# Keys, values and memory with tokens stationary, four heads at a time; x1's stage reordered

## The chip, the cores and the metric

One Trainium2 chip; the same program runs on 8 cores, each with data of its own. The metric is the device time in microseconds of the slowest core. Each core streams all the layer's weights: 208 tiles of 128 x 2048 float32 (1.0486 MB).

## The reference, cut

```
z = rmsnorm(x, g_attn) @ w_in                 # w_in is 2048 x 4608
q_a, k_a, v_a, q_m, x_b, g_b = split(z)       # 1024 x3, 512 x3
q_a, k_a = rmsnorm per head                   # 8 heads of 128
o_a = band attention over own + 8 past chunks # bias by distance
o_m = attention of q_m (normed) over 256 memory tokens
      # k, v = rmsnorm(mem) @ w_mem_kv, k normed per head, 4 heads
o_b = rg_lru(causal_dwconv(x_b)) * gelu(g_b)
x1 = x + concat(o_a, o_m, o_b) @ w_out
up = causal_dwconv(rmsnorm(x1) @ w_up)        # 2048 x 12288
y = x1 + (gelu(gate) * val) @ w_down          # 6144 x 2048
```
There are 512 prompt tokens and 32 tokens of a continuing stream with 128 cached keys and values.

## The kernel before

**Precision.** Every product is made of three in float32r: x_high by w_high, x_low by w_high, x_high by w_low. So each weight tile arrives in a raw place (`w_raw`), ScalarE copies it to `w_high` (L989) and VectorE writes raw minus high over the raw place (`w_low`, L1294). This pair is called the tile's split here. ScalarE has 2 high buffers up to the out stage (RAW_X = 4 raw places) and 4 behind it (RAW_F = 13 raw places, in the order RAW_TURN, on room that earlier stages leave).

**Stages.** Each core makes keys and values of 512 slots and answers for its own last 72 rows. Sixteen row blocks of 128 (k = 0..15) make up the depth of 2048. In the profiled run:
- 14 to 82.4 us: eight memory units (4 heads of k, 4 of v), one tile each: the weight block 128x128 is stationary and 256 memory tokens stream (`columns_unit`: L815 x_high, L816 x_low, L821 w_low). `mem_h`, `mem_l` (L1454, VectorE) are made first. The sums of the squares run beside it: of memory by GpSimd, of x by VectorE (`x_sum`, L1302 to 1305, on squares that ScalarE writes, 1024 columns at a time). GpSimd then multiplies x by its gain (L630, eight times 128x1024), and ScalarE makes `x_h` from it.
- to 135.2: sixteen row tiles (q_m, g_b, q_a twice; `rows_unit`: L862, L863, L867): the 72 own rows are stationary, 512 weight columns stream. Beside them GpSimd makes `x_l` = x - x_h (L637, 16 times) for the 440 foreign slots; VectorE makes that of the own 72.
- to 195.3: four x_b units with the recurrence and the memory heads' attention. The first waits, block by block, for every `x_h` and `x_l`.
- to 402.8: for each of 8 heads a key unit and a value unit, the weight block stationary, 512 tokens streaming. A key unit comes out as head dimension by token. Its norm over the head dimension is a matmul with a matrix of 1/128 (`norm_mean`, L682), ScalarE's root and a reciprocal of 128x512 on VectorE (`norm_unit`, L1348, 1356). A value unit is turned to token by dimension by four transposes (`turn_unit`, L772). Head h's scores, softmax and values follow inside the next units (L733; L1389 scales the probabilities). `last_units` (L839 to 847) interleaves the last two units. L1093 is an activation of the recurrence that reads PSUM.
- to 455.4: the out projection, 16 tiles, each with 12 matmuls of 72 stationary rows by 512 (`gather`, L880 to 897).
- 455.4 to 465: x1. VectorE adds (L1542), TensorE turns, ScalarE squares (L1199) and copies `x1_h` (L1204) by turns, VectorE makes `x1_l` (L1546).
- to the end: the feed-forward, 13 rounds over 12 groups, each of 4 value, 4 gate and 4 down tiles (`up_tile`: L943, L944, L948; `gather` for down).

**Order.** Nothing is planned at run time: each engine's program lists its instructions by hand, with semaphores between. SyncE's `load(c)` (L514) issues a tile's DMA when the place's earlier user is done (`tile_used`), so the stream runs ahead by the number of raw places. Small loads stand on the same queue: gates `rg`, cached memory keys and values, masks (1.9 MB) come right behind tile 7. `beside(u, n)` puts the small TensorE jobs between products.

## Time and profile before

| | |
|---|---|
| median of 3 runs | 886.56 us (886.03 to 887.48) |
| profiled run | 885.3 us, its span 883.5 (core 5, the slowest; cores 876.8 to 883.5) |
| TensorE matmul busy | 835.9 us, 95% |
| VectorE | 698.4 us, 79% |
| ScalarE | 576.5 us, 65% |
| GpSimd | 125.9 us, 14% |
| DMA | 229.56 MB, mean 260 GB/s |

Times count from the span's start. PE is TensorE's matmuls, PEld its weight loads, DVE VectorE, ACT ScalarE, POOL GpSimd, SP SyncE; L12 is line 12. "<-" behind a duration names what ended the idle time before. A stretch in which an engine's busy time equals the wall time is bounded by it; busy shares averaged over the span say little here, as the stages have different limits. PEclk is the granted TensorE clock as a share of full speed.

### The profile page before, as it was taken

How to read it: one execution, taken by the hardware profiler on the slowest of the kernel's cores; microseconds unless marked ns; L12 is line 12 of the kernel's file. 1: busy time of each engine (PE TensorE's matmuls, PEld its weight loads, DVE VectorE, ACT ScalarE, POOL GpSimd, SP SyncE). 2: the span in 40 equal slices, each digit the busy share in tenths (PEclk: the TensorE clock that was granted, in tenths of full speed). 3: DMA queues.
4: the chain of work that ended last, by engine and by line, in shares of the span. 5: the costliest groups of instructions: out<-in, count | busy, mean ns of one | idle time of the engine just before them, and what ended most of it. 6: DMA issues, size and time to landing. Idle time of an engine off the chain costs nothing.

```text
span 883.5 us, 10190 instructions; the slowest of 8 cores (876.8 to 883.5 us)
## 1 busy us (share of the span) xinstructions
PE 835.9 (95%) x3878; PEld 569.6 (64%) x3878; DVE 698.4 (79%) x760; ACT 576.5 (65%) x634; POOL 125.9 (14%) x117
## 2 busy tenths in 40 slices
PE   2898999899999999999998999999999999999988
PEld 1897547677787777886555566666666666555554
DVE  4897998778445544528879899999999998988988
ACT  6464795686323342425777878778778777777774
POOL 4744874101110111200000000000000000000000
PEclk9998999999999999999999999999999999999999
DMA  8884998222322332988899999999999999999994
GB/s 261 266 281 158 329 317 216 80 85 73 113 74 98 103 113 66 295 297 292 286 327 312 330 344 345 338 330 347 342 340 327 346 348 337 333 343 349 336 336 180
DMA packets 34796, 229.56 MB, mean 260 GB/s; under 512 B 4836, under 2 KB 5372, under 8 KB 8052
## 3 DMA queue, kind: packets, MB, share of 16 engines
q1 hardware_dynamic: 32364, 223.97, 74.6%
q0 software_dynamic: 2384, 4.94, 2.6%
q8 instruction: 31, 0.51, 0.2%
q14 instruction: 17, 0.14, 0.1%
HBM read 227.37 MB, written 3.00 MB: 261 GB/s over the span
## 4 chain that ended last, share of the span: by engine, by line
PE 65%; DVE 16%; DMA 9%; ACT 6%; issue 3%; SPq 0%; ACTq 0%; DVEq 0%
DMA w_raw<-in_w_down 7%; PE part L815 7%; PE part L816 7%; DVE w_low L1294 7%; PE part L821 7%; PE mean L893 4%; PE part L893 4%; PE score_pair L948 4%; PE score_pair L944 4%; PE score_pair L943 4%; PE turned_bank L948 3%; ACT w_high L989 3%; PE turned_bank L944 3%; PE turned_bank L943 3%; PE mean L897 2%
## 5 line engine op out<-in xcount | busy, mean ns | idle before, releaser
L1294 DVE TENSOR_TENSOR w_low<-w_raw,w_high 128x2048 fp32r<-128x2048 f32 x204 | 470.6, 2324 | 61.7 <-ACT w_high L989 59.3
L989 ACT CAST w_high<-w_raw 128x2048 fp32r<-128x2048 f32 x204 | 383.6, 1906 | 74.4 <-PE part L821 25.1
L815 PE MATMUL part<-x_h,w_high 128*128 128x512 f32 x288 | 120.5, 418 | 0.0
L816 PE MATMUL part<-x_l,w_high 128*128 128x512 f32 x288 | 112.9, 392 | 0.0
L943 PE MATMUL turned_bank<-w_high,x_h 128*72 128x512 f32 x192 | 75.8, 395 | 1.3 <-ACT w_high L989 1.2
L943 PE MATMUL score_pair<-w_high,x_h 128*72 128x512 f32 x192 | 76.0, 396 | 0.0
L944 PE MATMUL score_pair<-w_high,x_l 128*72 128x512 f32 x192 | 75.6, 394 | 0.0
L944 PE MATMUL turned_bank<-w_high,x_l 128*72 128x512 f32 x192 | 75.6, 394 | 0.0
L821 PE MATMUL part<-x_h,w_low 128*128 128x512 f32 x288 | 72.4, 398 | 0.0
L815 PEld LDWEIGHTS part<-x_h,w_high 128*128 128x128 f32 x288 | 54.5, 189 | 15.0 <-issue 4.1
L664 POOL DMA_DIRECT2D out_f_conv<-f_last x1 | 0.5, 546 | 444.7 <-ACT f_last L1232 444.7
L816 PEld LDWEIGHTS part<-x_l,w_high 128*128 128x128 f32 x288 | 54.4, 189 | 14.6 <-issue 3.9
L1224 ACT ACTIVATE conv<-up,par_f 128x70 f32<-128x70 f32 x96 | 35.2, 438 | 40.4 <-DVE up L1566 40.4
L821 PEld LDWEIGHTS part<-x_h,w_low 128*128 128x128 f32 x288 | 52.5, 188 | 10.1
L815 PE MATMUL part<-mem_h,w_high 128*128 128x256 f32 x128 | 36.7, 319 | 20.1 <-ACT w_high L989 14.0
L948 PE MATMUL turned_bank<-w_low,x_h 128*72 128x512 f32 x192 | 52.6, 396 | 1.4 <-DVE w_low L1294 1.4
L948 PE MATMUL score_pair<-w_low,x_h 128*72 128x512 f32 x192 | 52.5, 395 | 0.6 <-DVE w_low L1294 0.5
L1063 ACT ACTIVATE prob<-prob,row 72x640 f32<-72x640 f32 (+1 forms) x12 | 9.6, 799 | 64.7 <-DVE row L1383 64.6
L637 POOL TENSOR_TENSOR x_l<-x,x_h 128x440 fp32r<-128x440 f32 x16 | 43.2, 2714 | 20.9 <-ACT x_h L1011 20.9
L1576 DVE SCALAR_TENSOR_TENSOR conv<-up,par_f,conv 128x70 f32<-128x70 f32 x192 | 43.0, 287 | 2.5 <-ACT conv L1224 1.6
L815 PEld LDWEIGHTS part<-mem_h,w_high 128*128 128x128 f32 x128 | 27.5, 215 | 21.7 <-issue 18.5
L948 PEld LDWEIGHTS turned_bank<-w_low,x_h 128*72 128x72 f32 x192 | 26.6, 141 | 20.8 <-DVE w_low L1294 4.6
(253 smaller groups left out, 1317.6 us busy)
## 6 DMA issues: line engine op xcount, KB each, us to landing
w_raw<-in_w_up SPq DMA_DIRECT2D x96, 1024.0 KB, 18.8
w_raw<-in_w_down SPq DMA_DIRECT2D x48, 1024.0 KB, 24.7
w_raw<-in_w_in SPq DMA_DIRECT2D x20, 1024.0 KB, 5.0
w_raw<-in_w_wide SPq DMA_DIRECT2D x16, 1024.0 KB, 6.6
w_raw<-in_w_out SPq DMA_DIRECT2D x16, 1024.0 KB, 9.9
w_raw<-in_w_mem SPq DMA_DIRECT2D x8, 1024.0 KB, 10.4
x<-in_xT SPq DMA_DIRECT2D x4, 1024.0 KB, 16.4
mem<-in_memT SPq DMA_DIRECT2D x4, 512.0 KB, 11.6
```

What stands on the lines that cost most here:

```text
L637: nc.gpsimd.tensor_tensor(x_l[:, k, 0:OWN_AT], x[:, k, 0:OWN_AT], x_h[:, k, 0:OWN_AT].bitcast(F32), ALU.subtract).then_inc(x_low, 1)
L815: mm(out, w_h[:, w], high[:, k, :], start=k == 0, stop=False)
L816: mm(out, w_h[:, w], low[:, k, :], start=False, stop=False)
L821: ins = mm(out, w_l[:, k * P:(k + 1) * P], high[:, k, :], start=False, stop=k == KT - 1)
L893: mm(acc[n][0:ROWS, :], rows, high_of(c)[:, n * WIDE:(n + 1) * WIDE], start=first and rows is high, stop=False)
L943: mm(out, x1_h[:, k, :], high_of(c)[:, w], start=k == 0, stop=False)
L944: mm(out, x1_l[:, k, :], high_of(c)[:, w], start=False, stop=False)
L948: ins = mm(out, x1_h[:, k, :], low_of(c)[:, w], start=False, stop=k == KT - 1)
L989: nc.scalar.copy(high_of(c)[:], raw_of(c)[:]).then_inc(tile_high, 1)
L1224: ins = nc.scalar.activation(conv[:, which, i, :], up[:, which, i, 0:OUT], ACT.Identity, bias=col_f("conv_f_b", t), scale=col_f("conv_f_w" ...
L1294: vec.tensor_tensor(low_of(c)[:], raw_of(c)[:], high_of(c)[:].bitcast(F32), ALU.subtract).then_inc(tile_low, 1)
L1576: ins = vec.scalar_tensor_tensor(conv[:, which, i, :], up[:, which, i, k:k + OUT], col_f("conv_f_w", k * 2 * FT + t), conv[:, which, i, :] ...
```

## The change

- **Units.** The memory's eight units become `v_m` and `k_m`, four wide tiles each: 128 memory tokens are stationary (two blocks), 512 weight columns (four heads) stream. The eight key and eight value units become two groups of `k_a` and `v_a`, each with four wide tiles and four token blocks, summed in four PSUM banks. `wide_tile` replaces `columns_unit` there and `rows_unit`; x_b keeps its form. Their tiles, and the row tiles', come from `w_wide`.
- **Norms.** x's root per token becomes a factor of ScalarE's copy out of PSUM. Values then lie as they are wanted and are no longer turned. Keys are squared by ScalarE per token block, reduced and scaled by VectorE (16 scalings of 128 columns a group), and then turned by TensorE (`turn_keys`) through the bank of the means; ScalarE copies them out with their gain. A group's fourth token block is normed inside the next value unit, and the memory's keys inside q_m.
- **Front.** Sums of memory squares and of x squares both run on VectorE, each over whole 2-block squares, by adds of 512 or 1024 columns. The own rows get buffers of their own (`own_h`, `own_l`, four operations of four blocks each), so GpSimd's `x_l` covers all 512 slots. The first weight tile arrives and is copied in four pieces. The gates, the memory cache and the masks are loaded behind tile 23.
- **Attention.** The four heads of a key/value group follow one another inside value tiles 1 to 3 and the next key tiles; the last of them run in the out stage.
- **x1 and places.** RAW_F falls from 13 to 12. ScalarE's split of the second up tile stands behind x1's first copies, that of the third behind all copies, the squares behind it, and the fourth's behind x1's root. VectorE's splits stand between the `x1_l` groups.

```diff
+UNITS = ([("v_m", 0, G4), ("k_m", 0, G4), ("q_m", 0, G4), ("g_b", 0, G4), ("q_a", 0, G4), ("q_a", 1, G4)]
+         + [("x_b", j, 1) for j in range(RT)]
+         + [(kind, g, G4) for g in range(HG) for kind in ("k_a", "v_a")] + [("out", 0, KT)])
 U = {(kind, i): u for u, (kind, i, _) in enumerate(UNITS)}
 U_OUT = U["out", 0]
...
-RAW_F, HIGH_F = 13, 4
-IN_MEM, IN_X_LOW, IN_GATES, IN_OPEN, IN_ROWS = (4, 5), (6, 7), 8, (9, 11, 12), 10
-RAW_TURN = list(IN_MEM) + [IN_GATES, *IN_OPEN, IN_ROWS, 0, 1] + list(IN_X_LOW) + [2, 3]
-QUARTER = KT // 4
+RAW_F, HIGH_F = 12, 4
+IN_MEM, IN_X, IN_GATES, IN_ROWS, IN_OPEN = (4, 5), (6, 7, 8), 9, 10, (11, )
+RAW_TURN = list(IN_MEM) + [*IN_OPEN, IN_ROWS, 0, IN_GATES, IN_X[0], 1, IN_X[1], IN_X[2], 2, 3]
...
-                sp.dma_start(par[:, 0:PAR_FIRST], params[:, 0:PAR_FIRST]).then_inc(params_in, 16)
...
+                load_memory(0)
+                for n in range(FIRST_PIECES):
+                    some = slice(n * WIDE, (n + 1) * WIDE)
+                    sp.dma_start(raw_of(0)[:, some], source(0)[:, some]).then_inc(first_in[n], 16)
+                for g in range(1, KT // G4):
+                    load_memory(g)
+                    load(g)
                 sp.dma_start(par[:, PAR_FIRST:], params[:, PAR_FIRST:]).then_inc(params_rest_in, 16)
...
+                    load(RAW_X + g)
                     sp.dma_start(x[:, some, :], xT[:, some, :]).then_inc(x_in[g], 16)
-                    if g < 2:
-                        load(3 + g)
-                for c in range(RAW_X + 1, 2 * RAW_X):
+                for c in range(2 * RAW_X, FIRST_TILE[U["x_b", 0]]):
                     load(c)
                 sp.dma_start(rg[:], rg_w).then_inc(rg_in, 16)
                 sp.dma_start(mem_k[:, :, N_MEM:], cache_mkT).then_inc(mem_k_in, 16)
                 sp.dma_start(mem_v[:, MT:, :], cache_mv).then_inc(mem_v_in, 16)
+                sp.dma_start(masked_m[:], mask_m).then_inc(masks_in, 16)
                 sp.dma_start(mask[:], mask_a).then_inc(masks_in, 16)
-                sp.dma_start(masked_m[:], mask_m).then_inc(masks_in, 16)
-                for c in range(2 * RAW_X, TILES_1):
+                for c in range(FIRST_TILE[U["x_b", 0]], TILES_1):
                     load(c)
...
+                    if c == FIRST_IN[2]:
                         sp.dma_start(x_raw[:], x_own).then_inc(own_in, 16)
...
+                def turn_keys(u, t):
+                    pe.wait_ge(keys_normed, KEY[u, t] + 1)
+                    begin_mean((u, t))
+                    for h in range(TILES_4):
+                        ins = nc.tensor.transpose(mean_bank[:, h * P:(h + 1) * P], z_tok[:, key_slot(u, t), h * P:(h + 1) * P],
+                                                  eye(P))
+                    ins.then_inc(mean_ready, 1)
...
+                    if kind == "v_a":
+                        if n == 0 and sixth >= 3:
+                            turn_keys(u - 1, sixth - 3)
+                        if (n, sixth) == (1, 0):
+                            turn_keys(u - 1, 3)
+                        if n >= 1 and sixth == 2:
+                            scores(HM + TILES_4 * i + n - 1)
+                        if n >= 2 and sixth == 0:
+                            turn_probs(HM + TILES_4 * i + n - 2)
...
+                def wide_tile(u, n):
...
+                    tokens, last = token_tiles(u), n == G4 - 1
...
+                    def high_products(t):
+                        for i in range(G4):
+                            product(t, i, high, high_of(c), start=n == 0 and i == 0)
+                            product(t, i, low, high_of(c))
+                    def low_products(t):
+                        for i in range(G4):
+                            ins = product(t, i, high, low_of(c), stop=last and i == G4 - 1)
+                        return ins
...
+                    beside(u, n, 0)
+                    pe.wait_ge(tile_high, high_count(c))
+                    if kind == "v_m":
+                        pe.wait_ge(mem_low, G4 * (n + 1))
+                    if kind == "q_m":
+                        pe.wait_ge(own_low, n + 1)
+                    if last:
+                        pe.wait_ge(tile_low, high_count(c))
+                        for t in range(tokens):
+                            if t:
+                                beside(u, n, t + 1)
+                            high_products(t)
+                            ins = low_products(t)
+                            ins.then_inc(tile_used if t == tokens - 1 else sum_ready, 1)
+                        return
+                    for t in range(tokens):
+                        if n == 0:
+                            begin_sum(u, t)
+                        if t:
+                            beside(u, n, t)
+                        high_products(t)
+                    pe.wait_ge(tile_low, high_count(c))
+                    for t in range(tokens):
+                        if tokens == 4 and t % 2 == 0:
+                            beside(u, n, 4 + t // 2)
+                        ins = low_products(t)
+                    ins.then_inc(tile_used, 1)
...
+                    if c == TILES_X + 2:
+                        act.wait_ge(tile_used, FIRST_TILE[LAST_V] + 1)
+                    elif c == TILES_X + 3:
+                        act.wait_ge(tile_used, FIRST_TILE[LAST_V] + 3)
                     elif HIGH_BEFORE[c] is not None:
                         act.wait_ge(tile_used, HIGH_BEFORE[c] + 1)
                     nc.scalar.copy(high_of(c)[:], raw_of(c)[:]).then_inc(tile_high, 1)
...
+                def copy_sum_keys(u, t):
+                    kind, g, _ = UNITS[u]
+                    wait_sum(act, u, t)
...
+                    nc.scalar.mul(z_tok[:, key_slot(u, t), :], sum_bank(u, t)[:], factor).then_inc(sum_read[bank_of(u, t)], 1)
+                def square_keys(u, t):
+                    act.wait_ge(sum_read[bank_of(u, t)], BANK_USE[u, t] + 1)
+                    if KEY[u, t]:
+                        act.wait_ge(keys_reduced, KEY[u, t])
+                    nc.scalar.activation(z_sq[:], z_tok[:, key_slot(u, t), :], ACT.Square).then_inc(keys_squared, 1)
...
+                def root_keys(u):
+                    n = token_tiles(u)
+                    act.wait_ge(keys_reduced, KEY[u, n - 1] + 1)
+                    nc.scalar.activation(k_inv[:, 0:n, :], k_inv[:, 0:n, :], ACT.Sqrt, bias=eps[:], scale=1.0 / P
+                                         ).then_inc(keys_rooted, 1)
...
+                def copy_keys(u, t):
+                    kind, g, _ = UNITS[u]
...
+                    nc.scalar.mul(out, src, gain).then_inc(mean_read, 1)
...
+                    if kind == "v_a" and n == 0:
+                        copy_sum_keys(u - 1, 3)
+                        square_keys(u - 1, 3)
+                    if kind == "v_a" and n == 1:
+                        copy_keys(u - 1, 3)
...
+                    split(c + 1)
...
+                    if kind == "k_a" and n == 3:
+                        copy_sum_keys(u, 0)
+                        copy_sum_keys(u, 1)
+                        square_keys(u, 0)
+                        if g:
+                            copy_values(HM + 3)
+                        copy_sum_keys(u, 2)
+                        square_keys(u, 1)
+                        square_keys(u, 2)
+                    if kind == "v_a":
+                        if n == 0:
+                            root_keys(u - 1)
+                            for t in range(3):
+                                copy_keys(u - 1, t)
...
+                copy_sum_values(LAST_V, 3)
+                for n in range(1, AHEAD):
                     split(TILES_X + n)
-                norm_square(LAST_K)
-                for n in range(KT):
+                for n in range(KT - 1):
                     split(TILES_X + n + AHEAD)
...
+                for n in range(4):
+                    act.wait_ge(x1_turned, n + 1)
+                    for i in range(TILES_4):
+                        k = TILES_4 * n + i
+                        nc.scalar.mul(x1_h[:, k, :], x1_banks[n][:, i * ROWS:(i + 1) * ROWS], col("g_ffn", k)
+                                      ).then_inc(x1_high, 1)
+                    if n == 0:
+                        split(TILES_1 + 1)
+                split(TILES_1 + AHEAD)
                 for n in range(4):
                     act.wait_ge(x1_ready, n + 1)
                     if n:
                         act.wait_ge(x1_squared, n)
                     nc.scalar.activation(up_rows[:, 0, :], x1[:, n * WIDE:(n + 1) * WIDE], ACT.Square,
...
-                        if c and not hurry:
+                        if c and c > TILES_1 and not hurry:
                             split(c + AHEAD)
...
+                def add_x(s):
                     dve.wait_ge(squared, KT // 2 + s + 1)
-                    some = [squares[:, s % 2, n * SLOTS:(n + 1) * SLOTS] for n in range(2)]
-                    if s == 0:
-                        vec.tensor_tensor(x_sum[:], some[0], some[1], ALU.add).then_inc(x_reduced, 1)
-                    else:
-                        link(vec.tensor_tensor(x_sum[:], x_sum[:], some[0], ALU.add))
-                        vec.tensor_tensor(x_sum[:], x_sum[:], some[1], ALU.add).then_inc(x_reduced, 1)
-                    dve.wait_ge(x_reduced, s + 1)
+                    if s > 1:
+                        dve.wait_ge(x_reduced, s)
+                    before = squares[:, 0, :] if s == 1 else x_sums[:]
...
+                def low_own(g):
+                    some = slice(g * G4, (g + 1) * G4)
+                    dve.wait_ge(own_high, g + 1)
+                    vec.tensor_tensor(own_l[:, some, :], x[:, some, OWN_AT:], own_h[:, some, :].bitcast(F32), ALU.subtract
+                                      ).then_inc(own_low, 1)
...
+                def reduce_keys(u, t):
+                    dve.wait_ge(keys_squared, KEY[u, t] + 1)
+                    vec.tensor_reduce(k_inv[:, t, :], heads(z_sq[:]), AX.X, ALU.add).then_inc(keys_reduced, 1)
+                def norm_keys(u):
+                    n = token_tiles(u)
+                    dve.wait_ge(keys_rooted, K_UNITS.index(u) + 1)
+                    link(vec.reciprocal(k_inv[:, 0:n, :], k_inv[:, 0:n, :]))
+                    for t in range(n):
+                        for h in range(TILES_4):
+                            some = z_tok[:, key_slot(u, t), h * P:(h + 1) * P]
+                            ins = vec.tensor_scalar(some, some, k_inv[:, t, h:h + 1], None, ALU.mult)
+                        ins.then_inc(keys_normed, 1)
...
+                    if kind == "v_a" and n == 0:
+                        if g:
+                            low_values(HM + 3)
+                        reduce_keys(u - 1, 3)
+                    if kind == "k_a" and g and n:
+                        low_values(HM + n - 1)
+                    split(c + 1)
...
+                    if kind == "k_a" and n == 3:
+                        for t in range(3):
+                            reduce_keys(u, t)
+                    if kind == "v_a":
+                        if n == 0:
+                            norm_keys(u - 1)
+                        else:
+                            logits(job + n - 1)
+                            probs(job + n - 1)
...
+                for n in range(1, AHEAD):
+                    split(TILES_X + n)
+                for n in range(KT - 2):
                     split(TILES_X + n + AHEAD)
...
                     n, i = k // TILES_4, k % TILES_4
+                    if n and i == 0:
+                        split(TILES_1 + n - 1)
                     dve.wait_ge(x1_high, TILES_4 * (n + 1))
                     vec.scalar_tensor_tensor(x1_l[:, k, :], x1_banks[n][:, i * ROWS:(i + 1) * ROWS], col("g_ffn", k),
                                              x1_h[:, k, :].bitcast(F32), ALU.mult, ALU.subtract).then_inc(x1_low, 1)
```

## Rows read from the trace of the kernel before

**Rows 1.** Busy time by stage; columns as the header line has them.
```profile
core 5: us, PE busy (x) PEld busy (x) DVE busy (x) ACT busy (x) POOL busy (x), PEclk, DMA share, GB/s
...
31.40:82.40 51.00, 47.29 (x358) 45.88 (x357) 45.71 (x41) 26.00 (x26) 24.76 (x20) 0.93 0.70 225
82.40:135.20 52.80, 48.93 (x207) 26.82 (x208) 48.03 (x32) 44.74 (x46) 40.05 (x15) 1.00 0.91 306
...
195.30:402.80 207.50, 206.87 (x962) 164.83 (x961) 106.70 (x130) 81.92 (x100) 31.36 (x44) 1.00 0.42 141
402.80:455.40 52.60, 50.34 (x218) 30.15 (x216) 46.05 (x31) 34.88 (x25) 1.08 (x2) 0.97 0.90 306
455.40:480.00 24.60, 21.39 (x105) 13.12 (x105) 19.84 (x29) 22.43 (x35) 0.00 (x0) 1.00 0.88 312
...
500.00:770.00 270.00, 270.00 (x1214) 166.05 (x1211) 253.76 (x272) 214.95 (x223) 0.00 (x0) 1.00 1.00 340
770.00:883.50 113.50, 103.29 (x446) 59.04 (x444) 97.70 (x106) 79.73 (x83) 0.55 (x1) 1.00 0.90 309
```

**Rows 2.** VectorE's groups, 31.4 to 82.4: busy us, mean ns | idle before.
```profile
L1294 DVE TENSOR_TENSOR w_low<-w_raw,w_high 128x2048 fp32r<-128x2048 f32 x7 | 16.9, 2415 | 0.6 <-ACT w_high L989 0.6
...
L1348 DVE RECIPROCAL z_work<-z_work 128x256 f32<-128x256 f32 x4 | 7.0, 1750 | 0.5 <-ACT z_work L1030 0.5
```

**Rows 3.** VectorE's tile splits, 82.4 to 135.2.
```profile
L1294 DVE TENSOR_TENSOR w_low<-w_raw,w_high 128x2048 fp32r<-128x2048 f32 x16 | 41.0, 2568 | 4.6 <-ACT w_high L989 4.3
```

**Rows 4.** Timelines of GpSimd and VectorE: start us, duration us.
```profile
59.78 5.92 POOL L630 TENSOR_TENSOR x<-x,par 128x1024 f32<-128x1024 f32 x2 [2.56 <-ACT squares L1006]
...
61.56 2.38 DVE L1304 TENSOR_TENSOR x_sum<-x_sum,squares 128x512 f32<-128x512 f32 x1
63.98 2.27 DVE L1305 TENSOR_TENSOR x_sum<-x_sum,squares 128x512 f32<-128x512 f32 x1
```

**Rows 5.** Groups of the whole span, shapes kept apart.
```profile
L989 ACT CAST w_high<-w_raw 128x2048 fp32r<-128x2048 f32 x204 | 383.6, 1906 | 74.4 <-PE part L821 25.1 <-DMA w_raw<-in_w_up 20.9 <-DMA w_raw<-in_w_down 10.8
...
L1093 ACT ACTIVATE rec<-mean,par 128x512 f32<-128x512 f32 x8 | 5.5, 691 | 3.9 <-PE mean L702 3.9
...
L1363 DVE TENSOR_REDUCE rows_inv<-z_rows_sq 72x4 f32<-72x512 f32 x3 | 2.0, 671 | 0.0
...
L1389 DVE TENSOR_SCALAR prob<-prob,row 72x512 f32<-72x512 f32 x4 | 1.9, 483 | 0.1
```

**Rows 6.** Single lines: shortest/median/longest ns, first and last start.
```profile
L1454 DVE SCALAR_TENSOR_TENSOR mem_l<-mem,par,mem_h x16: 470/484/1493, 9.9 to 27.8; 128x256 fp32r<-128x256 f32 x16
...
L637 POOL TENSOR_TENSOR x_l<-x,x_h x16: 1132/2779/5230, 86.2 to 137.3; 128x440 fp32r<-128x440 f32 x16
...
L1304 DVE TENSOR_TENSOR x_sum<-x_sum,squares x7: 683/691/2383, 45.2 to 74.7; 128x512 f32<-128x512 f32 x7
```

**Rows 7.** TensorE's timeline, memory units and the first x_b unit.
```profile
42.14 2.26 PE L821 MATMUL part<-mem_h,w_low 128*128 128x256 f32 x16
...
80.24 2.15 PE L821 MATMUL part<-mem_h,w_low 128*128 128x256 f32 x16
...
146.48 1.02 PE L733 MATMUL score_pair<-mem_k,q 128*72 128x512 f32 x2
```

**Rows 8.** TensorE's timeline in a value unit behind a key unit.
```profile
214.73 1.13 PE L682 MATMUL mean<-z_work,mean_head 128*128 128x512 f32 x2 [0.38 <-ACT z_work L1025]
...
219.36 3.79 PE L821 MATMUL part<-x_h,w_low 128*128 128x512 f32 x16
```

**Rows 9.** Timeline behind x1, both engines; in brackets the idle time before.
```profile
463.43 9.14 ACT L989 CAST w_high<-w_raw 128x2048 fp32r<-128x2048 f32 x5 [0.42 <-DVE x_sums L1553]
...
465.39 0.45 PE L943 MATMUL turned_bank<-w_high,x_h 128*72 128x512 f32 x1 [1.24 <-ACT w_high L989]
```

**Rows 10.** The chain that ended last: start us, duration us, what.
```profile
555.07 0.94 PE turned_bank L948 x4
...
588.95 0.92 PE turned_bank L948 x4
...
744.94 31.98 DMA w_raw<-in_w_down
```

More of the change, by code:

```diff
@@ L108 @@
-MEAN = {what: n for n, what in enumerate(MEANS)}
-LAST_K = U["k_a", HA - 1]
-assert MEANS[-1] == LAST_K and LAST_K == U_OUT - 2
-TURNS = ([("rows", u) for u, (kind, _, _) in enumerate(UNITS) if kind in BY_ROW]
-         + [(what, a) for a in range(JOBS) for what in ("probs", "values")])
-TURN = {what: n for n, what in enumerate(TURNS)}
-def width_of(u):
-    kind = UNITS[u][0]
-    return WIDE if kind in BY_ROW else N_MEM if kind in ("mem_k", "mem_v") else SLOTS
-def turn_tiles(u):
-    return width_of(u) // P if UNITS[u][0] in TURNED else 0
@@ L814, in columns_unit @@
                         w = slice(k * P, (k + 1) * P)
-                        mm(out, w_h[:, w], high[:, k, :], start=k == 0, stop=False)
-                        mm(out, w_h[:, w], low[:, k, :], start=False, stop=False)
-                    pe.wait_ge(tile_low, c + 1)
+                        mm(out, w_h[:, w], x_h[:, k, :], start=k == 0, stop=False)
+                        mm(out, w_h[:, w], x_l[:, k, :], start=False, stop=False)
+                    pe.wait_ge(tile_low, high_count(c))
                     for k in range(KT):
@@ L1459, in _ @@
-                for u in range(U_OUT - 1):
-                    tiles = next_tiles(u)
-                    j = u - 1 - U["x_b", 0]
-                    if u == 1:
-                        dve.wait_ge(mean_read, MEAN["mem"] + 1)
-                        link(vec.reciprocal(mem_rstd[:], mem_rstd[:]))
-                    if u == U["q_m", 0] + 1:
+                for s in range(2):
+                    low_memory(s)
+                    split_piece(2 * s)
+                    split_piece(2 * s + 1)
@@ L1487, in _ @@
[L1487 to L1498 removed]
+                        logits(j)
@@ L1499, in _ @@
+                    if u - 1 in NORMED_ROWS and (n == 1 or UNITS[u][0] == "x_b"):
                         rows_norm(u - 1)
```

986 lines of the change are left out of this document (523 added, 463 removed).

## The prediction

> **What bounds the kernel now.** I read the busy times by stage first, then the groups of VectorE by stage, then the timeline where two engines meet, then the chain of waits for the end.
>
> The stages [rows 1] show three regimes. From 31.4 to 135.2 us (memory units, then the sixteen row tiles) VectorE is busy 45.7 of 51.0 and 48.0 of 52.8 us: it bounds. TensorE is busy there too, but in short matmuls that wait for splits. From 195.3 to 402.8 (keys and values) TensorE is busy 206.9 of 207.5 us and VectorE half of it: TensorE bounds alone, and nothing taken from another engine counts. In the feed-forward TensorE has no gap until 770, but DMA has none either: 340 GB/s at a share of 1.00. One group of twelve weight tiles takes 588.95 - 555.07 = 33.88 us [rows 10], and 12 x 1.0486 MB in that time is 371 GB/s. So TensorE eats tiles faster than they come, out of a lead built up before, and at 745 a tile takes 32 us to land [rows 10]: the lead is gone. After 770 TensorE is busy 103.3 of 113.5 us [rows 1]. **The end is set by DMA**: by when its stream last ran dry (about 460 to 478, while x1 was made; share 0.88 from 455 to 480) plus the tiles still to come at 3.08 us each. Ahead of that point every load is released by a used tile, so what TensorE gains before x1 moves the stream as well. A gain after it doesn't count, while a place less, or a delay in the first up tiles, does.
>
> **Part 1, memory units.** Before, eight units of 48 matmuls over 256 columns; from the third's last products at 42.14 to the eighth's at 80.24 a unit takes 7.6 us, and these end at 82.4, where the first row tile starts [rows 7]. After, eight wide tiles of 24 matmuls over 512 columns: at 16 in 3.63 us (3.79 less the last one's tail [rows 8]) that is 5.45 us a tile. Square, mean and root over tokens go, and with them VectorE's reciprocals (1.75 us each [rows 2], four, and one like them for the memory's own root). GpSimd's seven sums of memory squares move to VectorE.
> VectorE's list up to the third own split, which releases q_m: 16 mem_l at 0.48 [rows 6] = 7.7; nine tile splits at 2.29 = 20.6 (2.4 with disturbance [rows 2]); sums of memory squares 7 x 0.69 + 0.4 = 5.2; of x squares 7 x 1.25 + 0.69 = 9.4 (two adds at 0.69, less one start); own splits 1.4; small ones 0.3. Together 44.6. It can start at about 12 (an estimate: today 10, now behind the first square). ScalarE's split of tile c+1 waits for tile c-1, since there are two high buffers; I allow 6 us of VectorE idle for it. That gives 63, with GpSimd out of the way.
> GpSimd isn't: it multiplies x by its gain in this same stretch. In the timeline two such multiplies stand from 59.78 to 65.70, and the VectorE add that takes 0.69 alone [rows 6] takes 2.38 beside them [rows 4]. The two adds and two multiplies end at 66.25, 4.7 us after VectorE's split: less 2 x 0.69, a multiply holds VectorE off for 1.65 us. Today half of the eight fall beside a reciprocal, which isn't slowed; the reciprocals are gone. Eight times 1.65 is 13.2, so the bounds are 63 and 76. I take **70**, half hidden in the idle time: 12.4 us earlier than 82.4.
> The Trainium skill ("SBUF — State Buffer", section "SBUF: two separate sides") says that VectorE and GpSimd lock a shared port pair for a whole instruction, VectorE also when it reads two SBUF inputs against a GpSimd operation that reads SBUF. By that rule, this trace agrees with 0.69 against 2.38. Taken at its full word it is the second rival.
>
> **Part 2, row tiles.** 52.8 us for sixteen today. VectorE gains two key reductions (0.67 [rows 5]) and eight scalings of 128 columns (0.15 to 0.48, taken as 0.27, nearest to 0.48 for 512 columns [rows 5] with a fixed part) and loses two mem_v copies and most of the own split: +1.5. The splits run at 2.57 instead of 2.29 beside GpSimd's x_l [rows 3], which grows from 440 to 512 columns: +0.7. ScalarE (44.7 busy [rows 1]) gains four copies out of PSUM at 0.69 [rows 5], two squares, wider x_h copies and three roots, and loses 1.0: +5.8, so 50.5 of 52.8: it has next to no slack. The last tile of a unit now waits for its low half before its high products. I take **57** (bounds 51 and 61).
> The moved loads (gates, memory cache, masks, 1.9 MB) now stand on SP's queue right ahead of the first x_b tile: 1.9 MB at 340 GB/s is 5.6 us, of which about 2 come through (0 to 4). x_b starts at 70 + 57 + 2 = 129 against 135.2: **-6.2** (bounds -21 and +6).
>
> **Part 3, x_b, keys, values, out.** The x_b chain keeps its work: 0. Keys and values keep 768 matmuls of 128x512. 40 transposes of v become 40 of k: 0. The means go: two matmuls each, 1.13 us busy, some 0.87 on the engine [rows 8], seven in this stage: -6.1. Three of the last heads' value products and one turn move to out: -3.4. New is a wait at each seam from keys to values: copy 0.69, square 0.63, ScalarE's next split 1.91 [rows 5], VectorE's next split 2.29, then reciprocal and four scalings 1.3, together 6.9 us, where TensorE asks after three blocks of eight matmuls, 5.4 us: 1.5 each, +3.0. Behind that wait stand the last token block and all low products. Sum -6.5. The out stage: 192 matmuls at 0.231 = 44.3, and with its turns, scores and values 50.1; with 2 us of waits 52.1 against 52.6: -0.5. Part: **-7.0** (-11 to -2, the seam waits absent or doubled).
>
> **Part 4, x1 and the lead.** Today ScalarE squares and copies by turns, then splits from 463.43, and TensorE stands 1.24 us for it [rows 9]. After: four copies 1.0, split 1.9, twelve copies 2.9, split 1.9, squares 3.3, table and root 1.6, and only behind x1's factors the split of the fourth up tile: start at about 469.3 on today's clock. TensorE would ask at 467.6: the fourth tile ends at 474.3 instead of 471.4 or so, **+2.7** after a slightly earlier first add. And raw places fall from 13 to 12: **+3.1**, one tile at 3.08, as the stream ran full of places in the out stage both times (share 0.90 [rows 1]). Neither is bought back, as DMA is late afterwards. +5.8 (1 to 9).
>
> **Sum**, against the profiled execution (span 883.5, run 885.3): -6.2 - 7.0 + 5.8 = -7.4: span 876.1, run 877.9. The median of the runs shown is 886.56, so the forecast is **879.2**; its own range 873 to 885.
>
> **Rivals.**
> *The front gains in full* (0.25). For it: half of today's multiplies cost VectorE nothing, and GpSimd may fit into VectorE's new idle time. Then x_b starts at 63 + 53 + 1 = 117: -18.2 - 7.0 + 5.8 = -19.4: 867.2.
> *The port is held throughout* (0.12). Each multiply and each x_l adds its whole time to VectorE's: 76, and for the rows 46.0 of VectorE's own plus 16 x 0.83 (half of 1.65) = 59: x_b at 76 + 59 + 2 = 137. +1.8 - 7.0 + 5.8 = +0.6: 887.2, no change. That is the port rule of the Trainium skill's page "SBUF — State Buffer" at full weight. Against it: 16 x_l today cost 4.5 us on the splits, not 13.
> *GpSimd's own chain becomes the bound* (0.12). Its x_l now waits for x_h and the own split, is 16% wider, and x_b's first unit waits for every one, as today. It runs 1.1 to 5.2 us, median 2.8 [rows 6]; starting at 71, with 16 at the upper end, it ends at 154, and the first x_b unit at 158 against today's 146.5 [rows 7]: +11.5 - 7.0 + 5.8 = +10.3: 896.9. It decides over the forecast from a mean of 4.1 us, and is slower than today from 4.6. Against it: the median is 2.8, and today's last x_l starts at 137.3 [rows 6], seven microseconds ahead of its use.
> That keeps 0.51 for the forecast.
>
> **Range and chances.** 865 to 888: it takes in the first two rivals, and leaves out the third and a front that gains all while the seams cost nothing. A difference of 0.2% (1.8 us) is about what a measurement of this kernel can tell. Faster: 0.51 + 0.25 = 0.76; the same: 0.12; slower: 0.12.
>
> **What would show it.** q_m's first tile near 70 and x_b's first near 129; adds of x squares at 1.3 to 3 us beside GpSimd. Two TensorE stops of 1 to 2 us in the first value tiles. Keys and values some 201 us long. The fourth up tile waiting for ScalarE. DMA idle for some 6 us more around x1 than today, and a last landing 7 us earlier. Wrong, if the first row tile starts before 64 or after 76, if x_b waits for x_l, or if the seams stand for more than 3 us.

## The result: slower by 0.4%, and the profile after

The changed kernel takes 890.16 us (median of 10 runs, 888.50 and up), the one before 886.01 (885.32 to 887.59): ratio 1.0039, interval 1.0031 to 1.0048. The forecast was 879.2, faster with a chance of 0.76. The profiled run's span is 886.6 us against 883.5. In one of the ten runs (964.8 us) one die had a clock of 0.83 and its cores took some 70 us longer; such runs, which the kernel before has too, are left out of every ratio, and on a chip where each run is like that the other die's cores are compared.

Busy time by stage after the change, columns as in [rows 1]; the stages are memory, row tiles, x_b, keys and values, out, x1 with the first up tiles, and two stretches of the feed-forward:

```profile
core 6: us, PE busy (x) PEld busy (x) DVE busy (x) ACT busy (x) POOL busy (x), PEclk, DMA share, GB/s
31.40:72.47 41.07, 32.79 (x128) 26.05 (x126) 34.00 (x19) 24.03 (x23) 24.97 (x8) 0.86 0.76 262
72.47:139.91 67.44, 55.56 (x224) 32.86 (x224) 50.82 (x41) 45.08 (x49) 36.49 (x15) 0.90 0.77 250
139.91:198.97 59.06, 57.79 (x251) 43.98 (x252) 43.93 (x73) 40.11 (x51) 11.03 (x10) 0.97 0.42 119
198.97:399.30 200.33, 197.30 (x918) 158.99 (x917) 76.15 (x133) 76.93 (x100) 18.57 (x21) 1.00 0.41 142
399.30:451.72 52.42, 50.41 (x240) 32.59 (x239) 36.12 (x26) 33.21 (x29) 0.77 (x1) 0.97 0.84 280
451.72:480.00 28.28, 24.52 (x112) 14.66 (x111) 24.50 (x32) 24.71 (x36) 0.00 (x0) 0.94 0.89 309
...
500.00:770.00 270.00, 268.37 (x1205) 165.11 (x1203) 252.42 (x271) 213.71 (x223) 0.00 (x0) 1.00 1.00 341
770.00:886.60 116.60, 105.89 (x456) 60.70 (x456) 99.93 (x107) 81.86 (x84) 0.57 (x1) 1.00 0.90 306
```

The row that matters is the second. The row tiles took 52.8 us before [rows 1] and take 67.4 now, and no engine fills them: TensorE is busy 55.6, VectorE 50.8, ScalarE 45.1, DMA 0.77. A stage in which nothing is full waits by turns. x_b starts at 139.9 instead of 135.2. From there on the change does what it should: at x1's first add it is 2.5 us ahead (451.7 against 454.2), and then it loses 5.6 us to the end.

The chain of waits through the row tiles (start, duration, what) shows the turns:

```profile
72.47 4.21 PE sum L888 x12
76.76 1.92 ACT w_high L1066
78.70 2.29 DVE w_low L1495
80.99 1.48 DVE own_l L1542
82.47 2.21 DVE w_low L1495
84.82 4.54 PE sum L888 x12
89.43 1.91 ACT w_high L1066
...
117.21 3.01 PE sum L888 x12
120.23 0.33 SPq L542
...
120.60 0.43 SPq L564
...
124.39 0.33 SPq L568
...
124.77 13.17 DMA w_raw<-in_w_in
137.96 1.91 ACT w_high L1066
139.91 0.71 PE sum L869
```

TensorE does all twelve products of a tile, then ScalarE copies a next tile into the buffer so freed, then VectorE subtracts, then TensorE goes on. The twelve products take 3.01 us at 117.2 and 4.2 to 4.5 at the other three places, where the granted clock had fallen (last section). And the last piece is a transfer that takes 13.2 us, where the wide tiles have a median of 6.5: the first x_b tile behind 1.9 MB of small loads. Its load was free to go when tile 20 was done, at 123.0; SyncE issues the five small loads until 124.7 (L564 to L568) and gets to it at 124.8. TensorE's timeline has the stops, in brackets:

```profile
72.47 0.67 PE L888 MATMUL sum<-w_high,own_h 128*72 128x512 f32 x1 [4.78 <-issue]
84.82 0.42 PE L888 MATMUL sum<-w_high,own_h 128*72 128x512 f32 x1 [1.69 <-DVE w_low L1495]
101.02 0.43 PE L888 MATMUL sum<-w_high,own_h 128*72 128x512 f32 x1 [1.82 <-DVE w_low L1495]
117.21 0.43 PE L888 MATMUL sum<-w_high,own_h 128*72 128x512 f32 x1 [1.38 <-DVE w_low L1495]
132.26 0.42 PE L888 MATMUL sum<-w_high,own_h 128*72 128x512 f32 x1 [2.21 <-DVE w_low L1495]
139.91 0.71 PE L869 MATMUL sum<-x_h,w_high 128*128 128x512 f32 x1 [3.12 <-ACT w_high L1066]
```

The four in the middle are the fourth tiles of q_m, g_b and the two q_a: each is the first product of a tile, and it waits for a *low* half that it doesn't read. The row tiles' last product ends at 136.8, 64.3 us behind the first; the other 3.1 are the wait for the x_b tile.

In the key and value stage TensorE stops twice, at the two seams, and once in the out stage:

```profile
253.84 0.63 PE L736 MATMUL mean_bank<-par,z_tok 128*128 128x128 f32 x4 [1.27 <-issue]
355.11 0.63 PE L736 MATMUL mean_bank<-par,z_tok 128*128 128x128 f32 x4 [1.42 <-issue]
412.24 1.66 PE L803 MATMUL turn_bank<-prob_t,v 128*128 128x72 f32 x10 [2.01 <-ACT mix_h L1227]
```

Behind x1: VectorE's first add, TensorE's fourth up tile with its wait, and VectorE's first copy of the turned up sums; then the add and the copy of the kernel before:

```profile
451.72 2.70 DVE L1779 TENSOR_TENSOR x<-sum,x_raw 72x512 f32<-72x512 f32 x4 [4.77 <-PE sum L953]
468.47 0.46 PE L1018 MATMUL mean_bank<-w_high,x_h 128*72 128x512 f32 x1 [1.71 <-ACT w_high L1066]
481.68 0.45 DVE L1800 COPY up<-score_pair 128x288 f32<-128x288 f32 x1
```
```profile
454.20 0.67 DVE L1542 TENSOR_TENSOR x<-mean,x_raw 72x512 f32<-72x512 f32 x1
480.79 0.46 DVE L1561 COPY up<-score_pair 128x288 f32<-128x288 f32 x1
```

From add to copy it is 30.0 us now and was 26.6.

### The profile page after: what moved, and what is told of

Its sections match the earlier page's. It is cut to its first block, busy times and chain, and to the rows that moved or that the text cites. A ratio compares the mean times of both kernels' runs of the same rounds, so it can differ in the third digit from the quotient of the medians.

```text
span 886.6 us, 9739 instructions; the slowest of 8 cores (878.5 to 886.6 us)
## 1 busy us (share of the span) xinstructions
PE 831.3 (94%) x3672; PEld 561.2 (63%) x3672; DVE 654.1 (74%) x758; ACT 574.0 (65%) x645; POOL 97.5 (11%) x84
## 4 chain that ended last, share of the span: by engine, by line
PE 60%; DMA 13%; DVE 13%; ACT 7%; issue 5%; SPq 1%; ACTq 0%; DVEq 0%
PE sum L888 23%; DMA w_raw<-in_w_down 10%; PE sum L961 8%; DVE w_low L1495 7%; ACT w_high L1066 4%; PE sum L965 4%; PE score_pair L1018 3%; PE score_pair L1023 3%; PE score_pair L1019 3%; PE mean_bank L1023 3%; PE mean_bank L1018 2%; PE mean_bank L1019 2%; DMA w_raw<-in_w_wide 2%; DMA w_raw<-in_w_in 1%; DVE conv L1815 1%
## 5 line engine op out<-in xcount | busy, mean ns | idle before, releaser
L1066 ACT CAST w_high<-w_raw 128x2048 fp32r<-128x2048 f32 x203 | 382.3, 1906 | 98.2 <-PE sum L888 49.2
L888 PE MATMUL sum<-w_high,x_h 128*128 128x512 f32 x256 | 102.3, 400 | 0.0
L888 PE MATMUL sum<-w_high,x_l 128*128 128x512 f32 x256 | 100.1, 391 | 0.0
L1018 PE MATMUL mean_bank<-w_high,x_h 128*72 128x512 f32 x192 | 76.3, 398 | 1.8 <-ACT w_high L1066 1.7
L1019 PE MATMUL mean_bank<-w_high,x_l 128*72 128x512 f32 x192 | 76.0, 396 | 0.0
L888 PE MATMUL sum<-w_low,x_h 128*128 128x512 f32 x256 | 64.2, 394 | 0.0
L1023 PE MATMUL mean_bank<-w_low,x_h 128*72 128x512 f32 x192 | 53.3, 400 | 2.2 <-DVE w_low L1495 2.2
L888 PEld LDWEIGHTS sum<-w_high,x_l 128*128 128x128 f32 x256 | 48.2, 188 | 10.0 <-issue 0.5
L965 PE MATMUL sum<-w_low,ff_h 128*72 128x512 f32 x188 | 51.4, 395 | 3.3 <-DVE w_low L1495 3.1
L961 PE MATMUL sum<-w_high,ff_h 128*72 128x512 f32 x188 | 51.5, 396 | 0.5 <-ACT w_high L1066 0.3
L961 PE MATMUL sum<-w_high,ff_l 128*72 128x512 f32 x188 | 50.9, 393 | 0.0
L888 PE MATMUL sum<-w_high,mem_h 128*128 128x512 f32 x64 | 28.6, 462 | 14.4 <-ACT w_high L1072 10.9
```

Of the source, the lines that this page charges most:

```text
L888: return mm(sum_bank(u, t)[0:ROWS if kind in BY_ROW else P, :], rows[:, G4 * n + i, some], w[:, i * WIDE:(i + 1) * WIDE], start=start, sto ...
L961: mm(acc[n][0:ROWS, :], rows, high_of(c)[:, n * WIDE:(n + 1) * WIDE], start=first and rows is high, stop=False)
L965: ins = mm(acc[n][0:ROWS, :], high, low_of(c)[:, n * WIDE:(n + 1) * WIDE], start=False, stop=False)
L1018: mm(out, x1_h[:, k, :], high_of(c)[:, w], start=k == 0, stop=False)
L1019: mm(out, x1_l[:, k, :], high_of(c)[:, w], start=False, stop=False)
L1023: ins = mm(out, x1_h[:, k, :], low_of(c)[:, w], start=False, stop=k == KT - 1)
```

## The experiments

Each run is set against the kernel before on its own chip, as chips differ by 5 us (before: 886 and 891). "One die" marks rows in which the spans of four cores are compared (mean of the four, median of the runs, difference to the kernel before, with a 95% interval); profiles are read on those cores. The changed kernel itself ran on the first chip and on that of the one-die rows only, so the gain of a ratio row is taken from the first chip's 1.0039. The copies used have no blank lines, so their line numbers are lower. "Wait" is the fourth row tile's.

| kernel | against before |
|---|---|
| changed kernel, first chip | ratio 1.0039 (1.0031 to 1.0048) |
| changed kernel again, one die | +4.0 us (±1.8) |
| small loads ahead of tile 8 | 1.0106 (1.0036 to 1.0177) |
| wait undone | 1.0011 (0.9997 to 1.0026) |
| both | 0.9981 (0.9966 to 0.9997) |
| small loads spread | 1.0019 (0.9997 to 1.0041) |
| spread and wait undone, one die | -2.7 us (±1.1) |
| x without its gain | 0.9956 (0.9928 to 0.9985) |
| own rows first, one die | 0.0 us (±2.0) |
| TensorE kept busy, one die | +2.9 us (±1.7) |
| kernel before with 12 places, one die | +3.5 us (±1.5) |
| 13 places, one die | +0.6 us (±1.3) |
| x1's old order, one die | +1.4 us (±0.9) |
| all five edits, one die | -9.4 us (±1.7) |
| all five edits, another chip | 0.9879 (0.9862 to 0.9897) |

The yardstick for the one-die rows:

> The changed kernel as it is, as a yardstick on this chip: the chips differ in how long the same kernel takes (886 and 891 us for the kernel before), so each edit is read against the kernel before on its own chip, and against this run where the chip is the same. Expected 3.5 us over the kernel before, as on the first chip. If it is more than 1 us off that, the edits' gains against the changed kernel have to be read with that error.

It came out at +4.0, so an edit's gain in these rows is its distance from +4.0, which is itself uncertain by 1.8.

**The small loads moved back.** The five `dma_start` of rg, the memory cache and the masks go ahead of the loop from tile 8 on.

> The changed kernel with one thing undone: the gates, the memory cache and the masks (1.9 MB) are issued right behind the loads of x, ahead of tile 8, as before the change, and no longer ahead of the first x_b tile. Theory 1 (order of the queue): in the changed kernel the first x_b tile lands 13.2 us after its issue and ScalarE waits 7.65 us for it, because 1.9 MB stand ahead of it. Without them it lands in some 5 us, x_b starts at about 132.5 instead of 139.9 and the run is 6 to 7 us shorter (883 to 884). Theory 2 (the row tiles are late anyway): TensorE has its last row tile still to do while that load is under way, so only its idle 3.1 us and its slow restart go: x_b starts at about 136, 887. Theory 3 (moved cost): DMA is at 0.8 to 1.0 up to 55 us too, so the 1.9 MB put 5.6 us onto the first stage instead: no gain.

Not faster; with an interval of ±0.7% it can't be told from the changed kernel's own ratio. The trace tells more: x_b starts at 138.0, 1.9 us earlier, but q_m at 74.5, 2.0 us later. Over all eight cores q_m is 2.4 us later (mean 74.5 against 72.1) and x_b where it was (138.0 against 137.9). Theory 3 fits: the 1.9 MB moved their cost to the first stage.

**The wait undone.**

```
-                    if last:
+                    if last and tokens > 1:
                         pe.wait_ge(tile_low, high_count(c))
```

> The changed kernel with one edit: in a unit of the row tiles, the fourth tile no longer waits for its low half before its high products, but in front of its low products, like the other three and as before the change. Theory 1 (latency ring): TensorE stands 1.7, 1.8, 1.4 and 2.2 us at these four tiles for VectorE; eight products at 0.23 (1.84 us) fit in there, and as ScalarE's next split waits for that tile's end (two high buffers), each 1.4 to 1.8 us is gained in full: 6 us up to x_b, which starts near 134 instead of 139.9, and the run is 884 to 885. Theory 2 (VectorE or its port bounds the stage): the splits come no earlier, TensorE waits just as long, but behind the high products: under 1 us.

The ratio falls by 0.28%, 2.5 us, against 6 expected. The row tiles from first to last product in the changed kernel and without the wait, TensorE's last low products of the row stage, and the next product:

```profile
72.47:136.79 64.32, 55.56 (x224) 32.86 (x224) 50.80 (x40) 43.14 (x47) 36.49 (x15) 0.90 0.75 246
```
```profile
72.69:130.78 58.09, 53.26 (x224) 30.27 (x224) 51.10 (x40) 43.16 (x47) 38.61 (x15) 0.95 0.82 255
...
129.63 1.15 PE L732 MATMUL sum<-w_low,own_h 128*72 128x512 f32 x4
137.05 0.80 PE L717 MATMUL sum<-x_h,w_high 128*128 128x512 f32 x1 [6.27 <-ACT w_high L891]
```

The row tiles take 58.1 us instead of 64.3 and are done at 130.8: the ring was real and worth the 6 us that theory 1 says. TensorE stands 4.0 us less, and its products take 2.3 us less, as the clock falls less (0.95 for 0.90). But ScalarE waits 7.63 us for the first x_b tile, as before, TensorE now 6.27 instead of 3.12, and half of the gain goes there.

**Both.**

> Both edits, the small loads back ahead of tile 8 and the fourth row tile's wait behind its high products. If the queue and the ring are two separate causes, the gains add up: x_b starts near 127 to 129, the run is 877 to 879, which is the forecast's 879.2. If they cover one another (the load is late only while TensorE is late too), the sum is that of the larger one alone, about 883.

-0.58%, 5.2 us. The row tiles take 57.2 us (76.21 to 133.45): as long as the forecast's 57, though that was made for the kernel with the wait. What is missing stands ahead of them, q_m at 76.2.

**Both, with the small loads spread** (one each behind the loads of tiles 11, 13, 15, 17, 19).

> The changed kernel with the fourth row tile's wait behind its high products, and the five small loads one by one behind tiles 11, 13, 15, 17 and 19. With both edits and the loads ahead of tile 8, the row tiles took 57.2 us, but q_m started at 76.2 instead of 72.5, as the 1.9 MB now held up the first stage. Row tiles pass at 3.6 us each against some 3.1 for a transfer, so there is room for 1.9 MB among them. Theory 1: q_m at 72.5 and row tiles 57 to 58, x_b at 130, x1's first add at 442 to 443, the run 9 us shorter than the changed kernel: ratio 0.993 to 0.994. Theory 2 (the stream has no room there either): q_m at 72.5, but x_b at 133 to 134 as with the loads ahead: ratio 0.998.

-2.7 against +4.0: 6.7 us. The row stage, core 1:

```profile
71.26:130.82 59.56, 53.53 (x224) 30.33 (x225) 51.14 (x41) 46.00 (x50) 37.63 (x15) 0.95 0.86 280
```

q_m isn't late, and x_b starts at 130.8 without a stop, where the forecast had 129. The row tiles are 1 to 2 us longer than with the loads ahead (57.1 to 60.2 us on four cores here, 56.9 to 57.8 on eight there). The end gained less than the 9 us of theory 1, more than theory 2 gives.

**Spread alone**, the missing corner of the square.

> The changed kernel with the small loads one by one behind tiles 11, 13, 15, 17 and 19, and the fourth row tile's wait left as the change has it. It is the missing corner of the square: neither edit -> +4.0 us against the kernel before on the undisturbed die, wait alone -0.4, both -2.7. Theory 1 (two causes that cover one another in part): the load's lateness is only felt once TensorE is early, so spread alone gains 1 us or less (+3). Theory 2 (independent): it gains the 2.3 us that it adds on top of the other edit (+1.7). Theory 3 (spread, the loads slow the ring's own tiles, which wait for ScalarE and it for DMA): slower than the changed kernel.

-0.20%, 1.8 us, though its interval takes in the changed kernel's ratio: a gain in run time isn't shown. In the traces TensorE no longer stops ahead of x_b, and first row tile to x_b takes 64.3 us instead of 65.8 (means of eight cores). By themselves the two edits give 1.8 and 2.5 us, together 6.7 (±2.1). That they give more together than apart is within the error; the trace of the wait alone, where half of the gain ended in the wait for the load, speaks for it.

**GpSimd's multiplications away.** Only one column in 512 is multiplied, so x lacks its gain.

> The changed kernel with GpSimd's eight multiplications of x by its gain cut to one column in 512 each (the rest of x is left without its gain, so later values differ). It measures what GpSimd's work costs VectorE in the memory stage: q_m starts at 72.5 with it, and TensorE stood 3.1 and 4.8 us. Theory 1 (shared port): an add of 1024 columns takes 2.9 us beside a multiplication and 1.3 alone, and the two splits of 3.0 and 4.0 us take 2.3: about 12 us of VectorE's time go, q_m starts near 62 and the run is 9 to 10 us shorter. Theory 2 (ScalarE's squares or the stream bound it): q_m starts at 70 or later and the adds stay at 2.9.

VectorE's adds of 1024 columns, two in a row, in the changed kernel and without the multiplications:

```profile
49.59 5.75 DVE L1532 TENSOR_TENSOR x_sums<-x_sums,squares 128x1024 f32<-128x1024 f32 x2
55.26 3.98 DVE L1495 TENSOR_TENSOR w_low<-w_raw,w_high 128x2048 fp32r<-128x2048 f32 x1
```
```profile
50.97 2.55 DVE L1286 TENSOR_TENSOR x_sums<-x_sums,squares 128x1024 f32<-128x1024 f32 x2
```

1.6 us an add is what a multiplication holds VectorE off; the forecast had worked out 1.65 [rows 4]. q_m starts at 67.4, 5.1 us earlier, and over the eight cores 7.3 us earlier (mean 64.8 against 72.1; forecast: 6.6), less than the 10 of theory 1; it still stands 4.8 us for the own rows' low half. The run gains 0.83%, 7.4 us. The Trainium skill's page "SBUF — State Buffer", section "SBUF: two separate sides", says that VectorE and GpSimd lock one port pair for a whole instruction, VectorE also when it reads two SBUF inputs against a GpSimd operation that reads SBUF. These rows agree, with 2.87 us beside and 1.27 alone.

**The own rows first.** VectorE's list put them behind the last adds.

```
+                            if n == 3:
+                                low_own(0)
                             add_x(2 * n)
                             add_x(2 * n + 1)
```

> The changed kernel with VectorE's first operation on the own rows' low halves (0.76 us) moved ahead of the last two adds of x squares and the final sum. q_m's first tile has its weights split at 65.5 us and waits for this operation alone, which starts at 71.9 behind 6.4 us of adds. Theory 1: q_m starts at about 68 instead of 72.5, its end frees ScalarE's high buffer 4 to 5 us earlier, and the run is 2 to 3 us shorter, as the second tile then waits for VectorE's split behind the same adds. Theory 2 (VectorE's list is what counts, in whatever order): q_m starts earlier and the second and third tile stand for it; under 0.5 us.

0.0 against +4.0: 4.0 us, which with errors of 2.0 and 1.8 can't be told from the 2 to 3 expected. TensorE's timeline, core 1:

```profile
68.93 0.43 PE L732 MATMUL sum<-w_high,own_h 128*72 128x512 f32 x1 [1.34 <-issue]
75.12 0.42 PE L732 MATMUL sum<-w_high,own_h 128*72 128x512 f32 x1 [3.21 <-DVE own_l L1294]
```

The first tile goes ahead at 68.9. The second then stands for the next own split, but the first one's buffer is free: ScalarE's next split starts at 72.0 instead of 79.0 (the changed kernel on the same chip and core). Over the four cores q_m starts 5.1 us earlier and x_b 2.5, so half of what q_m gains reaches x_b.

**TensorE kept busy** ahead of q_m.

> The changed kernel with sixteen idle products (128x128 by 512 columns of the memory, into a bank that nobody reads) on TensorE while it waits for its first row tile. It stands 4.8 us there, and its clock is at half speed for the next six to eight products (0.43 us each instead of 0.23). Theory 1 (the clock matters): filled with 3.6 us of products, the clock stays up, the first row tile takes 2.8 us instead of 4.2, ScalarE's next split starts 1.3 us earlier and the run is 1 to 1.5 us shorter. Theory 2 (splits bound the stage): the first tile is shorter but its successors wait for the same VectorE splits: 0 to 0.3 us.

On two of the four cores the first row tile's products take 0.40 us each instead of 0.63, so the clock stayed up; on the other two most or all of them still take 0.63. In time it is 1.1 us under the changed kernel, within the error of 1.6: not shown either way.

**One place less in the kernel before**, and **one more in the changed one**.

> The kernel before, with 12 raw places behind the out stage instead of 13 (one of the three places in the open room is dropped) and nothing else. It prices one place by itself. Theory 1 (the stream sets the end, the forecast's term): one tile less lies ready when x1 stalls the stream, so the end comes one tile later, +3.1 us or +0.35%. Theory 2 (the lead is not used up, or the stall at x1 is shorter than the places): under 0.1%, no change.

+3.5 us: a place is a tile, as the forecast had it with 3.1.

```
-RAW_F, HIGH_F = 12, 4
+RAW_F, HIGH_F = 13, 4
-        x1 = over("x1", [ROWS, D], quarters[3])
+        x1 = over("x1", [ROWS, D], quarters[6])
```

x1 now lies over the raw x and is added in place; the freed quarter is the last entry of RAW_TURN.

> The changed kernel with a thirteenth raw place, on the quarter of x_high's room where x1 lay; x1 is added in place over the raw x it is made from. Nothing else differs. Theory 1 (the stream): 3.1 us shorter than the changed kernel, with x1's stage as long as it was; against the kernel before the ratio goes from 1.004 to 1.000 or 1.001. Theory 2 (what the end lost lies in the delay of the first up tiles alone): no gain from the place.

+0.6 against +4.0: 3.4 us back, the same price from the other side.

**x1's old order.**

> The changed kernel with x1's stage in the old order: the splits of the first two up tiles ahead of x1, squares and copies by turns, the third split behind x1's factors. It prices the new order. Theory 1 (the forecast's term): the fourth up tile started 2.7 us later by the new order, so the old one gives 2 to 3 us back: x1's first add to the first copy of the up sums falls from 30.0 to some 27 us (26.6 in the kernel before), and the run is 2 to 3 us shorter. Theory 2 (the new order starts the first up tile earlier and that is worth as much): no change or slower by up to 1 us.

+1.4 against +4.0: 2.6 us back. VectorE's add and copy on core 1:

```profile
454.51 0.68 DVE L1498 TENSOR_TENSOR x<-sum,x_raw 72x512 f32<-72x512 f32 x1
...
481.10 0.45 DVE L1514 COPY up<-score_pair 128x288 f32<-128x288 f32 x1
```

26.6 us from one to the other, as in the kernel before. The new order as such costs time.

**All five edits.**

> All edits that gained, together: small loads spread among the row tiles, the fourth row tile's wait behind its high products, the own rows' first low half ahead of the last adds, thirteen places, and x1's stage in the old order. Against the kernel before on the undisturbed die the single ones stood at -2.7 (loads and rows), +0.6 (place) and +1.4 (x1's order) where the changed kernel stands at about +3.5. If they add up: 3.5 - 6.2 - 2.9 - 2.1 - 2 = -9.7, about 877, ratio 0.989. If the lead hides part of it (the place and the shorter stall at x1 buy the same time), -6 to -8.

-9.4 us, where the sum said -9.7; but that sum took 2 for the own rows and 3.5 for the changed kernel. With the table's values (4.0 less 6.7, 4.0, 3.4 and 2.6) it is -12.7, so the gains add up in part, or fully within their errors. And on another chip:

> The kernel with all five edits once more, since every run of it so far was one in which one die was disturbed; on the other die it was 9.4 us under the kernel before. Expected: ratio 0.989 to 0.990 where both dies are undisturbed; TensorE's and VectorE's stages as before, so the end comes by as much earlier as x1 and the stream do.

876.24 us against 886.22: 1.2% under the kernel before, some 14 us under the changed one's 890.16 on the first chip, where the kernel before took 886.01. Its row tiles, and its keys and values:

```profile
68.05:131.13 63.08, 52.95 (x224) 30.85 (x225) 56.23 (x44) 48.04 (x53) 41.55 (x16) 0.95 0.87 288
...
191.41:393.00 201.59, 198.60 (x926) 159.59 (x925) 74.75 (x133) 77.99 (x102) 18.62 (x21) 1.00 0.41 142
```

The row tiles start 4.4 us earlier than in the changed kernel and take 59.1 to 63.1 us on the eight cores, more than the 57 to 60 with the loads and the wait alone: part of the earlier start goes again.

## Why the prediction was wrong, step by step

**What bounds it** was right as far as the runs show: what TensorE gained ahead of x1 came through to the end, and a place cost 3.5 us.

**Part 1, memory units:** q_m at 72.5 for 70, within its bounds. The price of the shared port was right (1.6 us for 1.65). What the list of VectorE's work hid is that the item which releases q_m stands behind 6.4 us of adds that q_m doesn't need. It also took the third own split for that item; the code waits for the first (`own_low, n + 1`). And it has the first row tile of the kernel before at 82.4, where the memory's products end; TensorE stood 1.1 us first:

```profile
83.49 0.43 PE L862 MATMUL part<-w_high,x_h 128*72 128x512 f32 x1 [1.11 <-DVE x_l L1475]
```

**Part 2, row tiles, is the step that failed.** x_b came at 139.9 instead of 129, 10.9 us later, and the run at 890.2 instead of 879.2. Of the 10.9, 2.5 are q_m's later start, 7.3 the row tiles (64.3 for 57) and 1.1 the wait for the moved loads (3.1 for 2). "The last tile of a unit now waits for its low half before its high products" names the main cause and gives it no term: the working has 52.8 + 1.5 + 0.7 = 55.0 from busy times, so at most 2.0 of the 57 can stand for it. A ring of three engines with two high buffers isn't in such a sum. Removed, the wait makes the row tiles 6.2 us shorter, 58.1. The term of the loads, "about 2 come through (0 to 4)", holds as long as that wait is there: TensorE stood 3.1 us here, and 0.8 to 3.8 on the eight cores. ScalarE's 7.65 us is mostly time in which TensorE still had row tiles to do. But the term isn't a constant: once the row tiles are earlier, TensorE stands 4.1 to 6.5 us for the same load. With both undone first row tile to x_b takes 57.2 us (loads ahead of tile 8) and 59.6 (loads spread).

**Part 3** was right in sum: -7.0 forecast, and from x_b's start to x1's first add the change gained 7.2. Keys and values take 200.3 us (forecast 201), the two seams stand for 1.27 and 1.42 us (1.5 each). The x_b stage is 1.0 shorter; the out stage is 1.0 longer than 51.4, not 0.5 shorter. That isn't its stop of 2.01 us, as the kernel before stood 1.91 there too: TensorE is busy 50.4 us instead of 49.2.

**Part 4:** +5.8 forecast, +5.6 measured from the first add to the end (-2.5 to +3.1). The new order cost 3.4 to the first copy (forecast 2.7) and 2.6 of run time; the place cost 3.5 and gave 3.4 (forecast 3.1).

**The rivals.** The port rival's start of x_b, 137, came nearest, and its time, 887.2, too, but not by its mechanism: VectorE is busy 50.8 of 67.4 us and waits for ScalarE. GpSimd's `x_l` take 2.5 us on average, below the 4.1 from which its rival decides; the last starts 0.5 us behind x_b's first product and nothing waits for it. The slower side had 0.12 and needed another mechanism than the one named: a ring of two buffers.

The range, 865 to 888, ended 2 us short. The bound of the row tiles, 61, was the end that was too near: they took 64.3, and no working is given for it.

## What to carry to other kernels

Where an edit moves a wait ahead of work that doesn't need it, walk the ring once (who frees the buffer, who fills it, who converts it) and price it: with two buffers, the four stops here, 7.1 us together, made the stage 6.2 us longer, though no engine was full. Small loads put ahead of a tile that is itself released late cost little while the tiles ahead of it are late too (3.1 us of TensorE's time) and twice that once they aren't (6.3); one by one between tiles that pass slower than they load, they made the row tiles 1 to 2 us longer. And a wait should be read with the list of the engine behind it: what releases the next stage belongs ahead of what doesn't.

## What the runs showed that was not expected

Granted TensorE clock (the column behind the busy times) in four stretches of the changed kernel:

```profile
23.00:28.00 5.00, 5.00 (x21) 4.17 (x20) 4.28 (x6) 5.00 (x8) 0.00 (x0) 0.82 1.01 357
59.30:62.50 3.20, 3.12 (x7) 2.48 (x8) 3.10 (x2) 0.33 (x1) 1.69 (x1) 0.50 0.52 207
75.00:77.00 2.00, 2.00 (x10) 1.22 (x9) 1.39 (x1) 0.24 (x1) 0.00 (x0) 0.96 0.00 0
85.50:89.00 3.50, 3.50 (x10) 1.98 (x9) 3.20 (x4) 1.29 (x4) 2.45 (x2) 0.52 0.92 241
```

Behind a stop of 3.1 us (59.4) the clock is at 0.50, its lower level of 1.2 GHz, until about 64.6, and behind the one of 4.8 us at 72.5 until 75.1. Behind that of 1.7 us at 84.8 the first products still run at full clock, and then it is at 0.52 from 85.3 to 88.8; ahead of that stop, from 82.1 on, TensorE had done only products of a single column. Behind the stop of 1.4 us at 117.2 it stays at 1.00. At 23 to 28 TensorE hadn't stopped since 13.3 and the mean was 0.82, neither of the two levels; no run here shows why. Over the row tiles it is 0.90, where it had been 1.00 [rows 1], and 0.95 without the wait: 2.3 us of the 6.2 that the wait cost are TensorE's products taking longer. Keeping TensorE busy through one stop, that at 72.5, gained 1.1 us, within the error, so what the clock costs by itself stays open.
